# GpSimd's rotation of the SWA queries and keys is placed behind the ten normalisations of the two latents on VectorE

## The edit

GpSimd's wait for `z_norm`, which stood between the rotations and the stores, now stands before the rotations, behind the copy of the SWA values. Nothing else moves.

```diff
             pool.tensor_copy(v_s[:], z[:, :, C_VS:MIX_COLS]).then_inc(v_s_rdy, 1)
+            pool.wait_ge(z_norm, 2 * TILES)
             qk = z[:, :, C_QS:C_VS].rearrange("p t (h d) -> p t h d", d=HD)
...
                          [(lambda v: v, pe_v[:, :, 0:16], pe_v[:, :, 16:32])])
-
-            pool.wait_ge(z_norm, 2 * TILES)
 
             def out(dst, src):
                 pool.dma_start(dst, src).then_inc(z_st, 16)
```

## The computation

```python
def _mixer_inputs(h, pos, w_in, g_q, w_uq, g_kv):
    z = h @ w_in
    q_lat, kv_lat, k_pe, q_s, k_s, v_s, gate_logits = _split(z, IN_SPLITS)
    q = (_rmsnorm(q_lat, g_q) @ w_uq).reshape(B, T, MLA_HEADS, MLA_QK)
    ...
    ckv = _rmsnorm(kv_lat, g_kv)
    kpe = _rope(k_pe[:, :, None, :], pos)[:, :, 0, :]
    q_swa = _rope(q_s.reshape(B, T, SWA_HEADS, SWA_HEAD_DIM), pos)
    k_swa = _rope(k_s.reshape(B, T, SWA_KV_HEADS, SWA_HEAD_DIM), pos)
    v_swa = v_s.reshape(B, T, SWA_KV_HEADS, SWA_HEAD_DIM)
    gates = jax.nn.sigmoid(gate_logits.astype(jnp.float32))
```

## Where the time went without the edit

| what | before |
|---|---|
| time, median of 3 runs | 971.54 us (968.38 to 996.29) |
| the profiled execution's own time | 969.17 us |
| its span | 967.5 us |
| busy: TensorE, VectorE, ScalarE, GpSimd | 922.6, 505.7, 399.6, 66.3 us |
| GpSimd's rotations, start of the first and start of the last instruction | 101.23 and 130.34 us |
| GpSimd's 24 stores of `z` issued | 131.00 to 143.56 us |
| first transposes of `z` on TensorE | 172.8 us |
| TensorE's granted clock, 100 to 112, 120 to 132, 160 to 172 us | 1.00, 0.50, 1.00 |

### Profiler output for the unedited kernel

One profiled execution on the slowest core, in us unless ns is written; L12 is line 12 of the kernel. 1 busy time (PEld: TensorE's weight loads), 2 busy tenths in 40 slices (PEclk: granted clock), 3 DMA queues, 4 the chain that ended last, 5 costly groups with the idle time before them and its releaser, 6 DMA issues.

```text
span 967.5 us, 14039 instructions
## 1 busy us (share of the span) xinstructions
PE 922.6 (95%) x5505; PEld 818.6 (85%) x5505; DVE 505.7 (52%) x817; ACT 399.6 (41%) x815; POOL 66.3 (7%) x67
## 2 busy tenths in 40 slices
PE   4999769999999999999999899999999999999997
PEld 3888669899977666699987799999999999888886
DVE  5522742333345334546457877777777775443124
ACT  6211402335444444544356654444445544333122
POOL 0300890040010000000000000000000000000000
PEclk9999979999999999999999999999999999999999
DMA  7622244153210000054562323333333323522202
GB/s 255 180 70 70 71 118 140 34 150 102 77 58 1 1 1 2 1 174 148 184 212 87 88 66 88 88 87 88 88 87 88 88 69 127 195 74 80 86 24 109
DMA packets 100908, 90.87 MB, mean 94 GB/s; under 512 B 8448, under 2 KB 85264, under 8 KB 100704
## 3 DMA queue, kind: packets, MB, share of 16 engines
q1 hardware_dynamic: 94528, 84.88, 28.2%
q10 hardware_dynamic: 5424, 3.25, 1.2%
q0 software_dynamic: 896, 1.92, 0.6%
HBM read 78.55 MB, written 12.40 MB: 94 GB/s over the span
## 4 chain that ended last, share of the span: by engine, by line
PE 92%; DVE 4%; ACT 2%; DMA 1%; issue 1%; DVEq 0%; ACTq 0%
PE ps L1082 25%; PE ps L1084 25%; PE ps L1083 25%; PE ps L1254 2%; PE ps L1298 2%; PE ps L1268 2%; DVE z L1593 2%; PE ps L1346 1%; PE ps L1226 1%; PE ps L1230 1%; PE ps L1294 1%; PE ps L1323 1%; PE ps L1333 1%; ACT junk_h L794 1%; DMA x_t<-in_x_prompt 1%
## 5 line engine op out<-in xcount | busy, mean ns | idle before, releaser
L1539 DVE TENSOR_TENSOR wlo<-raw,whi 128x1024 fp32r<-128x1024 f32 x59 | 77.1, 1312 | 214.8 <-ACT whi L739 207.3
L739 ACT ACTIVATE whi<-raw 128x1024 fp32r<-128x1024 f32 x59 | 62.0, 1056 | 182.3 <-PE ps L1084 172.9
L1082 PE MATMUL ps<-h_hi,wlo 128*128 128x320 f32 x288 | 92.0, 320 | 15.3 <-DVE wlo L1539 13.4
L1083 PE MATMUL ps<-h_lo,whi 128*128 128x320 f32 x288 | 89.8, 312 | 0.0
L1084 PE MATMUL ps<-h_hi,whi 128*128 128x320 f32 x288 | 89.8, 312 | 0.0
L1082 PE MATMUL ps<-sc_hi,t_lo 128*128 128x320 f32 x252 | 78.6, 312 | 3.9 <-ACT u L997 2.9
L1084 PE MATMUL ps<-sc_hi,t_hi 128*128 128x320 f32 x252 | 78.5, 311 | 0.0
L1083 PE MATMUL ps<-sc_lo,t_hi 128*128 128x320 f32 x252 | 78.5, 311 | 0.0
L987 ACT ACTIVATE t_hi<-wd 128x512 fp32r<-128x512 f32 x84 | 52.8, 628 | 57.1 <-DVE wd L1796 51.4
L1082 PE MATMUL ps<-whi,gu_lo 128*128 128x512 f32 x190 | 74.0, 390 | 0.2 <-DVE gu_lo L1868 0.2
L1083 PE MATMUL ps<-wlo,gu_hi 128*128 128x512 f32 x190 | 73.9, 389 | 0.0
(11 more groups left out here) (295 smaller groups left out, 2231.9 us busy)
## 6 DMA issues: line engine op xcount, KB each, us to landing
raw<-in_w_gate_up SPq DMA_DIRECT2D x44, 512.0 KB, 3.8
raw<-in_w_down SPq DMA_DIRECT2D x22, 512.0 KB, 3.7
raw<-in_w_in SPq DMA_DIRECT2D x16, 512.0 KB, 4.1
raw<-in_w_in SPq DMA_DIRECT2D x12, 480.0 KB, 4.2
gates_scratch<-gate_s SPq DMA_DIRECT2D x16, 320.0 KB, 2.4
gate_r<-gates_scratch SPq DMA_DIRECT2D x8, 640.0 KB, 4.0
raw<-in_w_branch SPq DMA_DIRECT2D x8, 512.0 KB, 4.9
raw<-in_w_out SPq DMA_DIRECT2D x8, 512.0 KB, 5.8
```

What stands on the lines that cost most here:

```text
L739: act.activation(whi[:, r % 2, :] if to is None else to, raw[:, r, :], ACT.Copy).then_inc(w_hi, 1)
L1082: pe.matmul(out, left[1], right[0], start=first, stop=False, skip_group_check=not own_group)
L1083: pe.matmul(out, left[0], right[1], start=False, stop=False, skip_group_check=not own_group)
L1539: dve.tensor_tensor(lo[:, place, :], raw[:, r, :], hi[:, place, :].bitcast(F32), ALU.subtract).then_inc(w_lo, 1)
```

## Measured

Change in run time: -1.7%.

| what | before | after |
|---|---|---|
| time, median of 8 runs each | 968.45 us | 952.78 us (951.23 to 953.71) |
| ratio, 95% interval | | 0.9834 (0.982 to 0.9847) |
| span of the profiled execution | 967.5 us | 950.7 us |
| TensorE's longest wait for `wlo`, 98 to 185 us | 13.4 us | none |
| the ten normalisations, VectorE | 14.05 + 5.70 us | 2.74 + 2.07 us |

Of the 16.8 us between the two spans some 0.9 us lies ahead of the changed stretch: VectorE's first split of the gate stage starts at 100.81 us before and at 99.87 us after.

The account below looks back on a forecast made before the run. The prediction took TensorE to bound the gate stage, except for one idle wait for a low weight part; 969.2 - 15.8 (about 2.4 of it slow clock) gave about 953.5 us, range 949 to 962.

Parts of the forecast that it names:

- The size of the gain: Gate stage, ScalarE's wait at the slow slot: 21.21 us in place of 5.39, a loss of 15.8 us to be regained.
- The remark that the whole slot ran at 0.50: Gate stage, TensorE's slot after the idle 13.43 us: said to run at granted clock 0.50, about 2.4 us of loss.
- The mechanism: VectorE's ten normalisations beside GpSimd's rotation: 14.05 + 5.70 us, read as contention between the engines that the change removes.
- The estimates for the normalisations alone: VectorE's normalisations without GpSimd: 0.5 us for 384 columns, 0.35 for 256, about 4.5 us in all.
- the 114 that was allowed for it: Gate stage, VectorE's split behind the normalisations: done by about 114 us, when TensorE ends its slot at 115.
- What else moved: Rotation from about 112 to 142 us, stores issued until about 155, transposes reached at about 157; neither ends a wait.
- The rotation meeting later splits: Later gate slots: the rotation now meets their splits; one split beside a rotation took 1.54 us, within a slot's 7.04.
- its lesser case: Later gate slots: splits stretched about fivefold, to 6 us or more, return 5 to 10 us; time about 960 us.
- The slow side of the range: Splits stretch the rotation threefold, to about 200 us; transposes wait some 44 us, time about 998; slower by over 2%: 0.03.

## Review

### Why the prediction was right, and where a step missed

The main cause: GpSimd's rotation, running beside VectorE's ten normalisations, made nearly every one of them wait until the running GpSimd instruction had ended. They took 19.75 us, the weight split behind them came late, and TensorE stood idle for 13.4 us and began its next slot at a granted clock of 0.50. The change separates the two; they take 4.81 us, TensorE neither waits nor slows, and 15.7 us are gained (968.45 to 952.78).

The size of the gain. The prediction read it from ScalarE, which waits for every gate slot: 21.21 us at the slow slot against 5.39 at the others, 15.8 us, of them 13.4 idle time and 2.4 slower clock. It gave 953.5 us; 952.78 was measured. One row thus held both the idle time and the clock behind it, and neither had to be modelled. The remark that the whole slot ran at 0.50 was too much: the clock is 0.50 from 128 to 132 us and 0.93 from 132 to 140. The sum did not use it.

The mechanism. The prediction took the slowness for contention between VectorE and GpSimd, from the same operation being fast elsewhere (1285 ns for 1024 columns). This held, and the runs said which kind. With the rotation in its old place but its instructions cut into five, the normalisations took 10.76 us in place of 19.75 for the same elements, and the kernel 962.18 us. With the change in place and GpSimd products on scratch tiles of its own run beside the normalisations, a normalisation took up to 4.02 us again and the kernel 965.65 us. So in these runs an instruction of either engine waits until the running instruction of the other has ended, with a common tile and without one, and what a normalisation or a split loses is the rest of the GpSimd instruction that is running. The Trainium skill states this in "SBUF — State Buffer", section "SBUF: two separate sides": a VectorE instruction with two inputs in SBUF and a GpSimd instruction that reads SBUF exclude each other, and whoever started first keeps the shared ports for its whole instruction. The traces agree: a split that met a 3.65 us product stood until it ended and was done 1.08 us after.

The estimates for the normalisations alone, 0.5 and 0.35 us, were a little low: they took 0.55 and 0.41. Five of each estimate make 4.25 us, where the prediction wrote about 4.5; 4.81 was measured. That left the split done at 112.4 us, inside the 114 that was allowed for it.

What else moved. The rotation was to run until 142 us, the stores to be issued until 155, TensorE to reach the transposes at 157. It was 140.7, 153.6 and 156.2, in a trace that runs 0.9 us earlier here, and no wait of TensorE ended on either.

The rotation meeting later splits. The prediction feared, as its lesser case, that splits might stretch fivefold, to 6 us or more, and give back 5 to 10 us. That step carried over a factor where the loss is an addition: in these rows a split waits for one GpSimd instruction to end, the longest of them 3.65 us. In the kernel after the worst split took 2.31 us, and with three splits moved among the normalisations, beside the rotation, 4.35, both short enough for a slot's 7.04 us.

The row by which the prediction held the splits harmless did not show this. It took the split at 100.81 us, 1.54 us long, for one that met the rotation. The rows before and after, VectorE's split and GpSimd beside it:

```profile
100.81 1.54 DVE L1539 TENSOR_TENSOR wlo<-raw,whi 128x1024 fp32r<-128x1024 f32 x1 [0.32 <-ACT whi L739]
100.55 0.72 POOL L678 COPY v_s<-z 128x640 f32<-128x640 f32 x1 [55.95 <-DVE z L1579]
101.23 4.64 POOL L475 TENSOR_TENSOR rope_a<-z,cos_t 128x1600 f32<-128x1600 f32 x1
105.81 3.67 POOL L476 TENSOR_TENSOR rope_b<-z,sin_t 128x1600 f32<-128x1600 f32 x1
...
99.87 1.54 DVE L1538 TENSOR_TENSOR wlo<-raw,whi 128x1024 fp32r<-128x1024 f32 x1 [0.32 <-ACT whi L738]
99.62 0.72 POOL L678 COPY v_s<-z 128x640 f32<-128x640 f32 x1 [55.84 <-DVE z L1578]
```

The split takes the same 1.54 us in the kernel after, where the rotation starts only at 111.34 us. What it met in both is the copy of the SWA values: the copy ends at 101.27 and 100.34 us, and the split is done 1.08 and 1.07 us later. The rotation's first product came behind that split and waited for it. So the prediction was right on the later splits, but in part by luck.

The slow side of the range. The prediction said that no row showed GpSimd slowed by VectorE. This was wrong, though it changed no term of the sum. The first product of the rotation took 4.64 us in the kernel before, behind that split, and the next, which did not meet one, 3.67. In the kernel after three of the four products are about 1 us longer in the same way, and in the kernel with GpSimd products on scratch tiles one that met two splits in a row took 5.59. The rotation as a whole kept its length (101.23 to 130.69 us before, 111.34 to 140.69 after), since a few splits now delay it where ten normalisations did.

Separating the engines was not the only way to the gain. With the rotation left beside the normalisations and only VectorE's weight splits moved ahead of them, the kernel took 951.90 us. The slow instructions were harmless once nothing that TensorE needs stood behind them.

### What to carry to other kernels

Where VectorE and GpSimd run beside each other on SBUF, count VectorE's instructions of the kind that waited here, which read two wide tiles, and set against each the length of the GpSimd instruction that it may meet: many short instructions against a few long ones is the bad pairing. Moving the long ones away gave 15.7 us here, and cutting them into five 6.2 (968.41 to 962.18). Not every VectorE instruction is hit. The reciprocal between the two groups of normalisations reads one small tile; in the kernel before it took 0.18 us at 121.23, though a GpSimd instruction ran from 120.85 to 122.69, and 0.18 us in the kernel after with GpSimd idle. No run tested whether the number of tiles read is what makes the difference:

```profile
121.23 0.18 DVE L1590 RECIPROCAL r_z<-sd_z 128x5 f32<-128x5 f32 x1
120.85 1.84 POOL L481 TENSOR_TENSOR z<-rope_a,rope_b 128x640 f32<-128x640 f32 x1
```

Then look for what stands behind the slow instructions in the same engine's order; here that alone set the price. The price itself is best read from the engine that waits once for each slot, as its wait holds the bound engine's idle time and the clock that follows.

### What the runs showed of the hardware that was not expected

The lower clock's share of the loss did not grow with the length of the idle stretch. After 13.4 us of idling, in the kernel before, the next slot lost 2.4 us to the lower clock (21.21 - 5.39 - 13.4); after 10.4 us, in the kernel after with GpSimd products on scratch tiles beside the normalisations, it lost 2.4 us too (18.21 - 5.39 - 10.4). TensorE came back at 0.50 in both.

With GpSimd's instructions cut into five, 4.9 us of idling were followed by a loss of 3.1 us (13.36 - 5.39 - 4.9). This is one execution whose granted clock was also lower later (0.91 from 185 to 400 us), so it is not shown that the shorter idling made the loss larger.
